# Piece order, replicated bias lines and the queue of the first weights in a two-layer encoder trunk

## The chip, the core and the metric

The kernel runs on one core of a Trainium2 chip. The metric is the device time of one execution in microseconds. Its engines are TensorE (PE; PEld is its weight load), VectorE (DVE), ScalarE (ACT), GpSimd (POOL) and SyncE (SP). Each has its own queue of instructions, and they meet at semaphores. SP does nothing here but issue transfers; ACT can issue them too.

## The reference

Sequence 1024, width 1024, two layers, all float32. Layer 0 joins two mixers: A is sliding-window attention with sinks and a relative bias, B is stick-breaking attention. Layer 1 has mixer C: attention over the own chunk of 64 and eight previous ones, with a bias per head and clipped distance. After each mixer comes a norm, then a mixture of experts (top group, then top 2), then a norm.

```python
def c_mixer(x, w_in, w_out, rel_table):
    q, k, v = jnp.split(x @ w_in, 3, axis=-1)
    y = chunk_band_attention(q.reshape(b, s, C_HEADS, HEAD_DIM), ...)
    return y @ w_out
# inside chunk_band_attention, for each chunk of queries
dist = qi[:, None] + left - kj[None, :]
idx = jnp.clip(dist, -(CHUNK - 1), C_REL_CLIP) + (CHUNK - 1)
bias = rel_table[:, idx]
sc = jnp.einsum('bqhd,bshd->bhqs', qc, kc) * scale + bias
p = jax.nn.softmax(sc, axis=-1)
```

The bias depends on key position minus query position alone. So one line per head holds all of it, and each row (query) of a bias tile is that line shifted by one element.

## The kernel before, in words

The program is a row of phases: load, then for each layer attention, mixer_out, route, experts and combine. A barrier stands between phases.

**Load.** SP fetches x in 8 tiles of 512 KB. PE transposes each tile in two groups of four 128x128 blocks, ACT evicts a group as the high part (x_hi, split_hi), DVE subtracts for the low part (x_lo, split_lo). Meanwhile DVE builds the two bias lines in SBUF: line_a with 8 partitions (heads) of 384, line_c with 16 partitions of 768. ACT issues the two bias tables, then the weights of the first three projection jobs (fetch_job), and, ahead of its fifth eviction, the lines to DRAM.

**Attention.** Work goes in pairs of heads. Layer 0 has 4 pairs of mixer A and 4 of B, layer 1 has 8 of C. Each pair has 8 steps, one for each tile of 128 queries. Step t of a pair has as many key blocks as the window allows: at most 2 for A, t + 1 for B, min(t, 4) + 1 for C. The projections of the next pair are cut into pieces and stand between the steps. A job is Q, K or V of one pair, has two halves of 512 columns (g), and each half two parts of 12 matmuls (128x512). A piece is one such part. All pieces after the first three jobs write the same PSUM bank, so a half waits until the one before has been kept by ACT and DVE.

PE's order in a step s is: the scores of step s + 1; pieces[s][0]; the transposes of the probabilities, blocks 0 to 3 of both heads ("low"); at a pair's first step also the values; pieces[s][1]; where there are more than four blocks the rest of the transposes ("high"); the product with the values of step s - 1 (apply). Low and high of one head use the same bank, so high waits until ACT (keep_turned, L641) has copied low out. FULL, EACH, OTHER and NONE say how many pieces stand at the two places in each of the 8 steps. FULL serves three B pairs of layer 0 and seven pairs of layer 1; it has 12 pieces.

**The queues around it.** SP's order in attention is fetch_bias(0), which waits for the lines in DRAM, then the weight fetches of the jobs (each waits until its buffer has been split), with a fetch_bias among them. Three raw weight buffers exist; jobs 3 and later all use buffer 0. ACT and DVE split a job's weights (split_w, L659 and L329) after the job two before it has been kept. In ACT's order split_w(4) stands ahead of the first exponential, and in DVE's ahead of the first lower, which is the operation that adds the bias (L772) and frees the scores' banks.

Each bias tile is 128 partitions by 256 (A) or 640 (C). Its rows are read from DRAM as overlapping windows of one line, one element further for each partition, and are stored mirrored; lower reads them backwards.

Of the kernel before, what the change touches and what calls it, by code (L numbers as in the profile page):

```python
# [8 lines left out]
F32 = mybir.dt.float32  # L9
# [131 lines left out]
FULL = [(1, 0)] * 4 + [(1, 1)] * 4  # L141
# [34 lines left out]
def build(nc, x, ab_w_in, ab_w_out, ab_sinks, t5_bias, c_w_in, c_w_out, c_rel_bias, ln_gain, ln_bias,  # L176
          moe_w_group, moe_b_group, moe_w_router, moe_b_router, moe_w_gate, moe_w_up, moe_w_down, out):
    ctx = ExitStack()
    with ctx:
# [9 lines left out]
        lines_a_dram = nc.dram_tensor("bias_lines_a", [8, LINE_A], F32)  # L189
        lines_c_dram = nc.dram_tensor("bias_lines_c", [16, LINE_C], F32)  # L190
        lines_a, lines_c = lines_a_dram.ap(), lines_c_dram.ap()

        def bias_rows(line_dram, length, head, width):

            return bass.AP(line_dram, head * length + length - P - width + 1, [[1, P], [1, width]])
# [93 lines left out]
        def fetch_job(eng, layer, i):  # L289
            slot = LAYERS[layer].slot[i]  # L290
            for c0, w, at in LAYERS[layer].jobs[i].cols:
                eng.dma_start(w_raw[slot].rearrange("p (c n) -> p c n", c=CH)[:, :, at:at + w],
                             w_in_of[layer].rearrange("(p c) n -> p c n", c=CH)[:, :, c0:c0 + w]
                             ).then_inc(raw_in_of[layer][slot], 16)
# [43 lines left out]
        def load():  # L338
# [9 lines left out]
            @block.sync  # L348
            def _(sp):
                for t in range(TILES):  # L350
                    sp.dma_start(rows_all[:, t, :], x[0, t * P:(t + 1) * P, :]).then_inc(x_in[t], 16)
                sp.dma_start(sinks[:], ab_sinks[0:1, :].to_broadcast([P, 8])).then_inc(sink_in, 16)
                sp.wait_ge(sink_in, 16)
# [20 lines left out]
            @block.scalar  # L374
            def _(act):
                with nc.allow_non_contiguous_dma(reason="32 x 8 table, once"):
                    act.dma_start(t5_tab[0:8, :], t5_bias.rearrange("b h -> h b")).then_inc(tab_in, 16)
                act.dma_start(rel_tab[0:16, :], c_rel_bias[0]).then_inc(tab_in, 16)
                for i in range(3):
                    fetch_job(act, 0, i)  # L380
                for g in range(2 * TILES):
                    if g == 4:

                        act.wait_ge(line_ready, 1)
                        act.dma_start(lines_a, line_a[0:8, :]).then_inc(lines_a_out, 16)
                        act.dma_start(lines_c, line_c[0:16, :]).then_inc(lines_c_out, 16)
                    act.wait_ge(turned, g + 1)
                    split_hi(act, cols_of(x_hi, g % 2, g // 2), by_chunk(g % 4)).then_inc(hi_kept, 1)

            @block.vector  # L390
            def _(dve):


                dve.wait_ge(tab_in, 32)
                edges = [m for m in range(384) if m == 0 or t5_bucket(m - 255) != t5_bucket(m - 256)] + [384]
                for a, b in zip(edges, edges[1:]):
                    k = t5_bucket(a - 255)
                    dve.tensor_copy(line_a[0:8, LINE_A - b:LINE_A - a], t5_tab[0:8, k:k + 1].to_broadcast([8, b - a]))
                dve.tensor_copy(line_c[0:16, 384:768], rel_tab[0:16, 319:320].to_broadcast([16, 384]))
                dve.tensor_copy(line_c[0:16, 65:384], rel_tab[0:16, 0:319])  # L400
                dve.tensor_copy(line_c[0:16, 0:65],
                                rel_tab[0:16, 0:1].to_broadcast([16, 65])).then_inc(line_ready, 1)
                for g in range(2 * TILES):
                    dve.wait_ge(hi_kept, g + 1)
                    split_lo(dve, cols_of(x_lo, g % 2, g // 2), by_chunk(g % 4),
                             cols_of(x_hi, g % 2, g // 2)).then_inc(lo_kept, 1)
# [12 lines left out]
        def attention(layer):  # L419
# [94 lines left out]
            def _(sp):  # L514
                def fetch_bias(n):
                    pair = plan.pairs[n]
                    if n == 0:
# [3 lines left out]
                    for h in range(2):  # L521
                        head = pair.p + 4 * h if pair.kind == "a" else 2 * pair.p + h
                        rows = (bias_rows(lines_a_dram, LINE_A, head, width) if pair.kind == "a" else
                                bias_rows(lines_c_dram, LINE_C, head, width))
                        sp.dma_start(bias[n % 2][h], rows).then_inc(bias_in[n % 2], 16)

                fetch_bias(0)
                for n in range(len(plan.pairs)):
                    for at, i in enumerate(plan.fills[n]):
                        sp.wait_ge(lo_ready, i if plan.slot[i - 1] == plan.slot[i] else 1)  # L530
                        fetch_job(sp, layer, i)
                        if at == 0 and n + 1 < n_soft:
                            fetch_bias(n + 1)
                sp.wait_ge(proj_done, 2 * len(plan.jobs))
# [197 lines left out]
            def _(dve):  # L732
# [29 lines left out]
                def lower(s, h):  # L762
                    pair, t = plan.at(s)
                    nk = pair.blocks[t] * P
                    dve.wait_ge(s_ready[h], s + 1)
# [3 lines left out]
                    if t == 0 and pair.kind == "a":  # L769
# [3 lines left out]
                                             in1=bias[pair.n % 2][h][:, 0:nk][:, ::-1], scale=-1.0, scalar=3.0e38,  # L773
# [71 lines left out]
            def _(pool):  # L845
                chain = Chain(pool, pool_seq)
                for n in range(n_soft):
                    pool.wait_ge(bias_in[n % 2], 32 * (n // 2 + 1))
                    first = CHUNK if n_a else 0
                    for h in range(2):  # L850
                        if first:
                            pool.memset(bias[n % 2][h][0:CHUNK, width - first:width], NEG)
                        pool.memset(bias[n % 2][h][0:CHUNK, 0:CHUNK], NEG)
                        ins = pool.memset(bias[n % 2][h][CHUNK:P, width - first - CHUNK:width], NEG)
# [957 lines left out]
```

## Time and profile before

| | |
|---|---|
| median of 3 runs | 2671.53 us (2670.46 to 2675.71) |
| the profiled execution | 2675.71 us |
| its span | 2673.9 us |
| PE busy | 2286.0 us, 85% |
| DVE busy | 1812.6 us, 68% |
| ACT busy | 1420.5 us, 53% |
| POOL busy | 581.5 us, 22% |
| mean granted TensorE clock | 0.926 |

Busy is the time in which an engine ran an instruction. The profiled execution is the slowest of the three, so the median is 4.2 us under it. The load phase ends at 30.0 us, attention of layer 0 fills the time up to about 435 us, and that of layer 1 runs from about 1310 to 1795 us; the experts take most of the rest.

### The profile page before, as it was taken

To read this page: it belongs to the slowest core of one execution; us is meant where nothing else is said; L and a number is where in the kernel's file an instruction comes from. 1 tells how busy PE (TensorE), PEld (TensorE's weight loads), DVE (VectorE), ACT (ScalarE), POOL (GpSimd) and SP (SyncE) were. 2 spreads that over 40 slices of the span, in tenths; PEclk is the share of its full clock that TensorE was granted. 3 is DMA by queue.
4 is the path that set the end of the run, shared out by engine and by line. 5 is a ranking of instruction groups with operands and counts; after the bars stand their busy time and mean duration, and the time that the engine had idled before them with its cause. 6 is when DMAs were issued, how large, how long until landed. Compare 5 with 4: busy or idle time off the path is not lost. (4 is left out here: it accounts for less than half of the span.)

```text
span 2673.9 us, 35450 instructions
## 1 busy us (share of the span) xinstructions
PE 2286.0 (85%) x12564; PEld 1862.1 (70%) x12564; DVE 1812.6 (68%) x2399; ACT 1420.5 (53%) x1705; POOL 581.5 (22%) x448
## 2 busy tenths in 40 slices
PE   7999997936999999992599999979649999999950
PEld 5767876835888887881478788868538888888840
DVE  3565556366888898885645455554458988889848
ACT  2454444215777777772344444442227777777732
POOL 0002332122232222322400000001212233232216
PEclk9999998958999999996699999999769999999985
DMA  3110012325999999996211111023329999999953
GB/s 111 29 29 28 29 32 82 111 110 214 369 367 367 373 369 367 372 353 231 75 42 38 39 35 43 27 66 111 145 91 366 377 379 379 372 370 360 361 221 144
DMA packets 125138, 533.52 MB, mean 200 GB/s; under 512 B 35904, under 2 KB 75864, under 8 KB 98408
## 3 DMA queue, kind: packets, MB, share of 16 engines
q1 hardware_dynamic: 102096, 496.86, 49.7%
q0 software_dynamic: 18432, 33.60, 3.4%
q10 hardware_dynamic: 4504, 1.66, 0.3%
q8 instruction: 66, 1.08, 0.2%
q14 instruction: 40, 0.33, 0.0%
HBM read 515.21 MB, written 50.39 MB: 212 GB/s over the span
## 5 line engine op out<-in xcount | busy, mean ns | idle before, releaser
L329 DVE TENSOR_TENSOR arena<-arena,arena 128x2048 fp32r<-128x2048 f32 (+1 forms) x454 | 946.4, 2119 | 98.6 <-ACT arena L1574 80.5
L1574 ACT CAST arena<-arena 128x2048 fp32r<-128x2048 f32 x380 | 705.0, 1918 | 183.6 <-PE psum L1368 103.8
L1368 PE MATMUL psum<-arena,arena 128*128 128x512 f32 x3072 | 737.2, 396 | 8.1 <-DVE arena L329 8.1
L1368 PEld LDWEIGHTS psum<-arena,arena 128*128 128x128 f32 x3072 | 571.8, 190 | 124.0 <-issue 5.6
L551 PE MATMUL psum<-arena,arena 128*128 128x512 f32 x2016 | 510.7, 405 | 5.9 <-ACT arena L659 5.8
L551 PEld LDWEIGHTS psum<-arena,arena 128*128 128x128 f32 x2016 | 375.2, 192 | 100.7 <-issue 11.6
L1379 PE MATMUL psum<-arena,arena 128*128 128x512 f32 x1536 | 367.6, 396 | 9.5 <-DVE arena L329 9.4
L1379 PEld LDWEIGHTS psum<-arena,arena 128*128 128x128 f32 x1536 | 288.4, 190 | 83.6 <-DVE arena L329 24.0
L320 PE MATMUL psum<-ident,arena 128*128 128x128 f32 x1024 | 160.4, 301 | 154.1 <-POOL arena L910 73.3
L329 DVE TENSOR_TENSOR arena<-psum,arena 128x512 fp32r<-128x512 f32 (+1 forms) x186 | 161.3, 873 | 172.8 <-ACT arena L1589 67.0
L320 PEld LDWEIGHTS psum<-ident,arena 128*128 128x128 f32 x1024 | 148.0, 198 | 181.0 <-POOL arena L910 82.9
L688 ACT ACTIVATE arena<-arena,arena 128x640 f32<-128x640 f32 (+4 forms) x192 | 120.0, 626 | 194.7 <-DVE arena L772 148.7
L1428 POOL COPY arena<-slot_rows 128x1 int32 (+1 forms) x64 | 62.9, 983 | 604.7 <-DMA expert_rows<-arena,arena 554.9
L994 PE MATMUL psum<-arena,arena 128*128 128x512 f32 x768 | 183.2, 396 | 8.1 <-ACT arena L325 6.3
L641 ACT COPY arena<-psum 128x512 f32<-128x512 f32 (+3 forms) x288 | 120.0, 466 | 129.9 <-PE psum L582 129.7
L994 PEld LDWEIGHTS psum<-arena,arena 128*128 128x128 f32 x768 | 143.6, 190 | 38.6 <-issue 6.8
L1431 POOL DMA_INDIRECT arena<-x_rows,arena x64 | 144.6, 2259 | 54.8 <-POOL arena L1428 53.1
L910 POOL TENSOR_TENSOR arena<-arena,arena 128x1024 f32<-128x1024 f32 x32 | 85.8, 2681 | 313.2 <-DVE arena L906 312.0
L582 PE MATMUL psum<-ident,arena 128*128 128x128 f32 x888 | 132.5, 280 | 23.2 <-POOL arena L876 9.2
L582 PEld LDWEIGHTS psum<-ident,arena 128*128 128x128 f32 x888 | 107.5, 143 | 52.2 <-POOL arena L876 12.1
L604 PE MATMUL psum<-arena,arena 128*64 128x128 f32 x1776 | 129.4, 287 | 0.0
L772 DVE CUSTOM_DVE_ANT_0 arena<-psum,arena 128x640 f32<-128x640 f32 (+3 forms) x192 | 104.9, 572 | 35.2 <-PE psum L570 34.5
(143 smaller groups left out, 1910.6 us busy)
## 6 DMA issues: line engine op xcount, KB each, us to landing
arena<-in_moe_w_gate SPq DMA_DIRECT2D x64, 2048.0 KB, 10.7
arena<-in_moe_w_up SPq DMA_DIRECT2D x64, 2048.0 KB, 8.6
arena<-in_moe_w_down SPq DMA_DIRECT2D x64, 2048.0 KB, 8.8
arena<-expert_rows SPq DMA_DIRECT2D x16, 1024.0 KB, 13.0
x_rows<-arena SPq DMA_DIRECT2D x24, 512.0 KB, 2.8
arena<-x_rows SPq DMA_DIRECT2D x24, 512.0 KB, 6.5
arena<-in_c_w_in SPq DMA_DIRECT2D x24, 512.0 KB, 4.1
arena<-in_x SPq DMA_DIRECT2D x16, 512.0 KB, 7.2
```

Of the source, the lines that this page charges most:

```text
L320: m = pe.transpose(dst_bank[:, j * P:(j + 1) * P], rows[:, c0 + j:rows.shape[1]:stride], ident[:])
L329: return eng.tensor_tensor(tile, src, high.bitcast(F32), ALU.subtract)
L551: mm = pe.matmul(job_bank(i, g), w[:, c * P:(c + 1) * P], xs[:, c, half_cols(g)], start=(a == 0), stop=(a == 23))
L582: mm = pe.transpose(bank(B_TURN + h)[:, (b - 4 * g) * P:(b - 4 * g + 1) * P], probs_of(s, h)[:, b * P:(b + 1) * P], ident[:])
L604: mm = pe.matmul(bank(B_OUT)[DH * h:DH * (h + 1), (t % 4) * P:(t % 4 + 1) * P], v_r[pair.kv][:, (kt + b) * P + DH * h:(kt + b) * P + DH * ...
L641: copy(probs_t[s % 2][h][:, a:b], bank(B_TURN + h)[:, 0:b - a]).then_inc(t_copied[h], 1)
L688: act.activation(probs_a[s % 2][h][:, 0:ahead + nk], biased[h][:, 0:ahead + nk], ACT.Exp, bias=low[s % 2][h], scale=-1.0, accum_out=rowsum ...
L994: return pe.matmul(bank(2 * (t % 2) + half), ys[:, c, t * P:(t + 1) * P], w[:, c, half * BANK:(half + 1) * BANK], start=(k == 0 and c == 0 ...
L1368: mm = pe.matmul(bank(o), cs[:, c * P:(c + 1) * P], ws[:, c * FF:(c + 1) * FF], start=(k == 0 and c == 0), stop=(k == 2 and c == CH - 1))
L1379: mm = pe.matmul(bank(B_Y + s), hs[:, c * P:(c + 1) * P], ws[:, c * D + s * BANK:c * D + (s + 1) * BANK], start=(k == 0 and c == 0), stop= ...
L1431: pool.indirect_dma_start(out=rows[b], out_offset=None, in_=x1_dram, in_offset=bass.IndirectOffsetOnAxis(ap=token[b], axis=0), bounds_chec ...
L1574: act.copy(w_hi[w][:, cols], self.raw[w][:, cols]).then_inc(hi_ready[w], 1)
```

## The change

Four things are done at once. FULL has its eight entries in the other order: two pieces in each of the first four steps of a pair, one in each of the last four. The bias lines are no longer mirrored, and each is written to DRAM 128 times, so that row q of a head starts at its own copy; the tile is read with a row step of m - 1 elements, and lower and the masks on POOL read it forwards. The weights of the first three jobs are issued by SP behind x instead of by ACT. The replicated line_c is written by SP in the attention phase of layer 0, behind fetch_bias(0), and line_a by ACT at its old place.

```diff
-FULL = [(1, 0)] * 4 + [(1, 1)] * 4
+FULL = [(1, 1)] * 4 + [(1, 0)] * 4
...
-        def bias_rows(line_dram, length, head, width):
-
-            return bass.AP(line_dram, head * length + length - P - width + 1, [[1, P], [1, width]])
+        lines_a = nc.dram_tensor("bias_lines_a", [8, P * LINE_A], F32).ap()
+        lines_c = nc.dram_tensor("bias_lines_c", [16, P * LINE_C], F32).ap()
...
             def _(sp):
...
+                for i in range(3):
+                    fetch_job(sp, 0, i)
...
             def _(act):
...
-                for i in range(3):
-                    fetch_job(act, 0, i)
...
-                        act.dma_start(lines_a, line_a[0:8, :]).then_inc(lines_a_out, 16)
-                        act.dma_start(lines_c, line_c[0:16, :]).then_inc(lines_c_out, 16)
+                        act.dma_start(lines_a.rearrange("h (q m) -> h q m", m=LINE_A),
+                                      line_a[0:8, :].unsqueeze(1).to_broadcast([8, P, LINE_A])
+                                      ).then_inc(lines_a_out, 16)
...
-                        rows = (bias_rows(lines_a_dram, LINE_A, head, width) if pair.kind == "a" else
-                                bias_rows(lines_c_dram, LINE_C, head, width))
-                        sp.dma_start(bias[n % 2][h], rows).then_inc(bias_in[n % 2], 16)
+                        m = dram.shape[1] // P
+                        rows = dram[head:head + 1, P - 1:P - 1 + P * (m - 1)]
+                        sp.dma_start(bias[n % 2][h], rows.rearrange("o (q k) -> (o q) k", k=m - 1)[:, 0:width]
+                                     ).then_inc(bias_in[n % 2], 16)
...
                 fetch_bias(0)
+                if layer == 0:
+                    sp.dma_start(lines_c.rearrange("h (q m) -> h q m", m=LINE_C),
+                                 line_c[0:16, :].unsqueeze(1).to_broadcast([16, P, LINE_C])
+                                 ).then_inc(lines_c_out, 16)
...
-                                             in1=bias[pair.n % 2][h][:, 0:nk][:, ::-1], scale=-1.0, scalar=3.0e38,
+                                             in1=bias[pair.n % 2][h][:, off:off + nk], scale=-1.0, scalar=3.0e38,
```

SP's queue before, from the load phase to the fetches of the first pair. arena_51 is x's buffer, arena_54 to arena_56 are the three raw weight buffers, arena_360 and arena_361 a pair's two bias tiles.

```order
L351 DMA arena_51<-in_x 128x1024 x8
L352 DMA sinks<-in_ab_sinks 128x8
L1778 UNCONDITIONAL_BRANCH
L513 UNCONDITIONAL_BRANCH
L525 DMA arena_360<-bias_lines_a 128x256
L525 DMA arena_361<-bias_lines_a 128x256
L292 DMA arena_54<-in_ab_w_in 128x8x64 x2
```

The same stretch of the change, where the bias tiles are arena_359 and arena_360 and line_c in SBUF is arena_52:

```order
L346 DMA arena_51<-in_x 128x1024 x8
L347 DMA sinks<-in_ab_sinks 128x8
L287 DMA arena_54<-in_ab_w_in 128x8x128
L287 DMA arena_55<-in_ab_w_in 128x8x64 x2
L287 DMA arena_56<-in_ab_w_in 128x8x128
L1783 UNCONDITIONAL_BRANCH
L509 UNCONDITIONAL_BRANCH
L522 DMA arena_359<-bias_lines_a 128x256
L522 DMA arena_360<-bias_lines_a 128x256
L527 DMA bias_lines_c<-arena_52 2048x1x768
L287 DMA arena_54<-in_ab_w_in 128x8x64 x2
```

Four weight fetches now stand behind x, and the write of 2048 rows of 768 stands between the first bias tiles and the fetch of job 3.

PE's queue before, in a late step (t of 4 or more) of layer 1. L551 are the pieces, L582 the transposes (x4 the low group of one head, a single one the high group), L604 apply.

```order
L570 MATMUL psum<-arena_8514,arena_8508 128x320 x2
L551 MATMUL psum<-arena_49,arena_8504 128x512 x8
L551 MATMUL psum<-arena_50,arena_8504 128x512 x4
L582 MATMUL psum<-ident,arena_8525 128x128 x4
L582 MATMUL psum<-ident,arena_8526 128x128 x4
L551 MATMUL psum<-arena_50,arena_8504 128x512 x4
L551 MATMUL psum<-arena_49,arena_8506 128x512 x8
L582 MATMUL psum<-ident,arena_8525 128x128
L582 MATMUL psum<-ident,arena_8526 128x128
L604 MATMUL psum<-arena_8531,arena_8516 64x128
```

The same kind of step of the change, where L555 are the pieces, L586 the transposes and L608 apply:

```order
L574 MATMUL psum<-arena_8515,arena_8509 128x320 x2
L555 MATMUL psum<-arena_49,arena_8504 128x512 x8
L555 MATMUL psum<-arena_50,arena_8504 128x512 x4
L586 MATMUL psum<-ident,arena_8526 128x128 x4
L586 MATMUL psum<-ident,arena_8527 128x128 x4
L586 MATMUL psum<-ident,arena_8526 128x128
L586 MATMUL psum<-ident,arena_8527 128x128
L608 MATMUL psum<-arena_8532,arena_8517 64x128
```

The piece between the low and the high transposes has gone to an early step of the pair, where there is no high group.

## Rows read from the trace of the kernel before

**Rows 1.** Windows: stretch and length, busy us per engine, clock, DMA share, GB/s.

```profile
224.90:263.57 38.67, 38.67 (x280) 31.74 (x278) 20.73 (x15) 16.76 (x30) 13.13 (x10) 1.00 0.10 28
1374.40:1401.50 27.10, 27.10 (x196) 22.26 (x194) 16.24 (x40) 11.36 (x23) 0.58 (x4) 1.00 0.23 64
1765.00:1770.00 5.00, 4.16 (x40) 3.24 (x40) 4.07 (x13) 2.78 (x8) 0.00 (x0) 1.00 0.01 3
```

**Rows 2.** Timeline of the load phase: start, us, engine line, idle before and releaser.

```profile
1.81 14.95 ACTq L292 DMA_DIRECT2D arena<-in_ab_w_in  x4
...
7.54 1.97 PE L320 MATMUL psum<-ident,arena 128*128 128x128 f32 x8 [0.31 <-DMA arena<-in_x]
...
9.92 0.17 DVE L401 COPY arena<-arena 16x65 f32<-16x65 f32 x1
16.79 1.28 ACT L325 ACT_TABLE_LOAD   x1 [16.79 <-issue]
...
18.70 3.27 DVE L329 TENSOR_TENSOR arena<-psum,arena 128x512 fp32r<-128x512 f32 x5 [8.61 <-ACT arena L325]
...
25.55 4.49 DVE L329 TENSOR_TENSOR arena<-psum,arena 128x512 fp32r<-128x512 f32 x7 [0.16 <-ACT arena L325]
```

**Rows 3.** Timeline of a late step of layer 1.

```profile
1387.22 1.03 PE L582 MATMUL psum<-ident,arena 128*128 128x128 f32 x8
...
1387.85 1.07 ACT L641 COPY arena<-psum 128x512 f32<-128x512 f32 x2 [0.77 <-PE psum L582]
...
1388.01 3.00 PE L551 MATMUL psum<-arena,arena 128*128 128x512 f32 x12
...
1390.85 0.39 PE L582 MATMUL psum<-ident,arena 128*128 128x128 f32 x2
...
1391.16 1.09 PE L604 MATMUL psum<-arena,arena 128*64 128x128 f32 x16
1391.54 1.04 ACT L659 CAST arena<-arena 128x1024 fp32r<-128x1024 f32 x1
```

**Rows 4.** Timeline of layer 1's last step, which has no pieces.

```profile
1789.47 1.09 PE L582 MATMUL psum<-ident,arena 128*128 128x128 f32 x8
...
1790.81 0.33 PE L582 MATMUL psum<-ident,arena 128*128 128x128 f32 x1 [0.24 <-ACT arena L641]
...
1791.29 0.33 PE L582 MATMUL psum<-ident,arena 128*128 128x128 f32 x1 [0.16 <-ACT arena L641]
...
1791.55 0.88 PE L604 MATMUL psum<-arena,arena 128*64 128x128 f32 x12
```

**Rows 5.** Timeline of PE and PEld between one half and the next.

```profile
79.61 0.60 PE L582 MATMUL psum<-ident,arena 128*128 128x128 f32 x4
...
81.18 2.59 PEld L551 LDWEIGHTS psum<-arena,arena 128*128 128x128 f32 x12 [0.26 <-DVE arena L748]
...
213.75 0.44 PE L604 MATMUL psum<-arena,arena 128*64 128x128 f32 x4
...
215.01 3.02 PE L551 MATMUL psum<-arena,arena 128*128 128x512 f32 x12
```

**Rows 6.** Windows: a load of x and weights, and the loads of w_out.

```profile
10.00:15.00 5.00, 0.00 (x0) 0.00 (x0) 0.09 (x1) 0.00 (x0) 0.00 (x0) 1.00 1.04 385
385.00:393.00 8.00, 7.05 (x78) 5.13 (x74) 3.65 (x5) 3.69 (x11) 1.82 (x3) 1.00 1.04 237
```

**Rows 7.** Timeline of the start of layer 0's attention.

```profile
55.65 1.04 ACT L659 CAST arena<-arena 128x1024 fp32r<-128x1024 f32 x1
...
57.98 0.55 SPq L292 DMA_DIRECT2D arena<-in_ab_w_in  x1
...
66.09 1.05 ACT L659 CAST arena<-arena 128x1024 fp32r<-128x1024 f32 x1 [9.40 <-PE psum L551]
...
69.53 0.72 PE L570 MATMUL psum<-arena,arena 64*128 64x256 f32 x6 [3.06 <-DVE arena L772]
```

**Rows 8.** DMA issues from 57 to 63 us: KB each, us from issue to landing.

```profile
arena<-in_ab_w_in SPq DMA_DIRECT2D x1, 512.0 KB, 4.2
```

More of the change, by code:

```diff
@@ L186, in build @@
         o_dram = nc.dram_tensor("expert_rows", [PAIRS, D], F32).ap()
-        lines_a_dram = nc.dram_tensor("bias_lines_a", [8, LINE_A], F32)
-        lines_c_dram = nc.dram_tensor("bias_lines_c", [16, LINE_C], F32)
-        lines_a, lines_c = lines_a_dram.ap(), lines_c_dram.ap()
-        def bias_rows(line_dram, length, head, width):
-            return bass.AP(line_dram, head * length + length - P - width + 1, [[1, P], [1, width]])
+        lines_a = nc.dram_tensor("bias_lines_a", [8, P * LINE_A], F32).ap()
+        lines_c = nc.dram_tensor("bias_lines_c", [16, P * LINE_C], F32).ap()
         ident = sb("ident", [P, P])
@@ L287, in build, with fetch_job @@
         w_out_of = (ab_w_out[0], c_w_out[0])
-        def fetch_job(eng, layer, i):
+        def fetch_job(sp, layer, i):
             slot = LAYERS[layer].slot[i]
             for c0, w, at in LAYERS[layer].jobs[i].cols:
-                eng.dma_start(w_raw[slot].rearrange("p (c n) -> p c n", c=CH)[:, :, at:at + w],
+                sp.dma_start(w_raw[slot].rearrange("p (c n) -> p c n", c=CH)[:, :, at:at + w],
                              w_in_of[layer].rearrange("(p c) n -> p c n", c=CH)[:, :, c0:c0 + w]
@@ L397, in _ @@
                     k = t5_bucket(a - 255)
[L398 to L401, printed above, removed]
+                    dve.tensor_copy(line_a[0:8, a:b], t5_tab[0:8, k:k + 1].to_broadcast([8, b - a]))
+                dve.tensor_copy(line_c[0:16, 0:384], rel_tab[0:16, 319:320].to_broadcast([16, 384]))
+                dve.tensor_copy(line_c[0:16, 384:703], rel_tab[0:16, 318::-1])
+                dve.tensor_copy(line_c[0:16, 703:768],
                                 rel_tab[0:16, 0:1].to_broadcast([16, 65])).then_inc(line_ready, 1)
@@ L516, in fetch_bias @@
                     pair = plan.pairs[n]
+                    dram = lines_a if pair.kind == "a" else lines_c
                     if n == 0:
@@ L533, in _ @@
                             fetch_bias(n + 1)
+                if layer == 0:
+                    sp.wait_ge(lines_c_out, 16)
                 sp.wait_ge(proj_done, 2 * len(plan.jobs))
@@ L764, in lower @@
                     nk = pair.blocks[t] * P
+                    off = width - nk
                     dve.wait_ge(s_ready[h], s + 1)
@@ L851, in _ @@
                         if first:
-                            pool.memset(bias[n % 2][h][0:CHUNK, width - first:width], NEG)
-                        pool.memset(bias[n % 2][h][0:CHUNK, 0:CHUNK], NEG)
-                        ins = pool.memset(bias[n % 2][h][CHUNK:P, width - first - CHUNK:width], NEG)
+                            pool.memset(bias[n % 2][h][0:CHUNK, 0:first], NEG)
+                        pool.memset(bias[n % 2][h][0:CHUNK, width - CHUNK:width], NEG)
+                        ins = pool.memset(bias[n % 2][h][CHUNK:P, 0:first + CHUNK], NEG)
                     ins.then_inc(bias_ready, 1)
```

## The prediction, made before the changed kernel ran

> **What bounds the kernel now.** I read the busy share by slices first, then windows over the two attention phases, then the timeline of the first 70 us, then the timeline of single steps. TensorE is the busiest engine, and in the steps that carry projection work it never idles: the stretch of four late steps has 27.10 us of PE work in 27.10 us in layer 1, and 38.67 in 38.67 in layer 0 [rows 1]. So there PE sets the time, and any new wait of PE lands in the total at its full size. The start is different: PE, DVE and ACT stand idle until 16.8 us, because ACT issues four weight fetches that take it 14.95 us before it can load its table and evict the first transposes [rows 2].
>
> The change has four parts: the order of the projection pieces (FULL), the replicated bias lines in DRAM, the move of three weight fetches from ACT's queue to SP's, and the removal of the reversed read.
>
> **1. FULL.** The same 12 pieces of 12 matmuls run per pair, so PE's work is unchanged; what changes is what they cover. Steps 4 to 7 of a pair have more than four key blocks, so their transposes come in a low group of four blocks and a high group, through the same bank; "high" waits until ACT has copied "low" out. Before, a second piece lies between the two. In a late step of layer 1 the low group starts at 1387.22, ACT copies from 1387.85 for 1.07 us, and PE spends 1388.01 to 1390.85 in the piece and finds the bank free: low to next is 0.79, high to next 1391.16 - 1390.85 = 0.31, 1.10 us in all [rows 3]. After, steps 4 to 7 have one piece, ahead of the low group, and nothing between. The trace of before shows this situation once undisturbed, in the last step of the last pair, which carries no pieces: low starts 1789.47, the high transposes start 1790.81 and 1791.29, each behind ACT's copy, and the next work starts 1791.55, so 2.08 us [rows 4]. The wait is 2.08 - 1.10 = 0.98 us.
> Count: layer 1 has 7 FULL pairs x 4 steps x 0.98 = 27.4 us. Layer 0 has 3 FULL pairs x 4 steps, where the high group grows from one block to four; eight transposes take PE 0.79 us, like the low group of rows 3, and the first head's can run while ACT copies the second's: the second head starts no earlier than 1791.29 - 1789.47 = 1.82 us after the low group, so at four blocks the wait is about 1.82 + 0.40 - 0.79 - 0.79 = 0.64 us. I take 0.8 as mean: 12 x 0.8 = 9.6 us.
> In step 7 the V half now ends before the low group, and the split of the next weights (ACT, 1.04 us [rows 3]) runs in front of ACT's copy. It ends about 1.1 us after the piece, against 0.5 us at which the copy would have begun: +0.6 us for the 8 pairs that have a next job to split, 4.8 us.
> All pieces write one bank. With two pieces per early step a half ends with every step, and the next waits until ACT and DVE have kept it. At 79.61 to 81.18 this takes 1.57 us from the next operation's start and PE just catches it [rows 5]. In step 1 to 2 of a pair PE has only 215.01 - 213.75 = 1.26 us of other work [rows 5]: 0.3 us x 10 pairs = 3.0 us. Steps 0, 2 and 3 have over 1.6 us.
> Sum of FULL: 27.4 + 9.6 + 4.8 + 3.0 = 44.8 us. Bounds: 0 if ACT's copy were hidden, which rows 4 speak against, and 60 if the gaps also brought PE down to the lower clock for part of the time. In layer 1's last pair a stretch with 0.84 us of idle PE in 5 us kept a granted clock of 1.00 [rows 1], so I take nothing for it. Early steps give nothing back, since they had no idle time.
>
> **2. The start.** ACT no longer issues weights. It is free once its two small fetches are issued, at 1.8 us, so its table load hides before x lands. PE has four groups of transposes done by 9.5 us, DVE builds the lines until 10.09 and is then the first late thing [rows 2]; its 16 splits took 30.04 - 18.70 = 11.34 us. So the phase ends at about 21.4 instead of 30.04: a gain of 8.7 us, if the rest keeps up. The three weights come behind x in SP's queue and, at the 385 GB/s of 10 to 15 us [rows 6], land with it by about 18 us.
>
> **3. The replicated lines.** The bias lines of mixer A (write A below) are 8 x 128 x 384 x 4 B = 1.57 MB from 8 partitions, those of mixer C (write C) 16 x 128 x 768 x 4 B = 6.29 MB from 16 partitions, where before 12 and 48 KB went. Their source is the point. Loads on all partitions run at 385 GB/s, but the w_out loads, each on 64 partitions, run at 237 GB/s with the DMA engines just as busy (1.03 to 1.04) [rows 6]. So a transfer on few partitions keeps 16 engines occupied and moves less. For 16 partitions the trace has no row. Fast end: no loss, 385 GB/s, 16.3 us. Slow end: in proportion to partitions from 237, 59 GB/s, 107 us. I take the geometric mean of 237 (the nearest row) and 59, 118 GB/s, 53 us, and for 8 partitions half that rate, 59 GB/s, 27 us.
> The Trainium skill (SBUF — State Buffer, "Door 1: The DMA port swizzle") says that DMA reaches SBUF through 16 ports, that partitions 0 to 63 reach only 8 of them and 0 to 15 only 4 at some 27 GB/s each; the 237 GB/s here are near the 218 it gives for 64. By it the two writes would take about 58 and 29 us, and the forecast would rise by some 7 us.
> Who waits: ACT issues A at about 10.2 us; it starts moving about 1.3 us later (an estimate: 512 KB take 4.2 us to land [rows 8], of which 1.4 are data at 385 GB/s, and I count half of the rest ahead of them), takes 27, and shares 8 engines with x and the weights (3 us): 41 us. SP's fetch_bias(0) waits for it, and behind it in SP's queue stand C (start about 43.5, end about 97) and then W3, the fetch of job 3, which reaches SBUF at L = about 100. The bias itself is not late.
> Before, ACT split W3 at 55.65, SP issued W4 2.33 us later (57.98), it landed in 4.2, and ACT split it at 66.09, 3.44 us ahead of PE's restart at 69.53 [rows 7, 8]. This chain now hangs on L: PE restarts at L + 2.33 + 4.2 + 3.44 = L + 10. With L = 100 that is 110 against 69.5: +40.5 us. This replaces the gain of part 2 (which is spent waiting), it isn't added to it. The cover ends at L = 51; from there each microsecond counts. Fast end: A done at about 22, C from 24 to 40, L = 43: no wait, and the 8.7 us are kept. Slow end: L = 180, +121 us.
>
> **4. The reads.** The bias rows are as long as before, 128 per fetch. The forward read changes only DVE's own operation, and wherever projection work runs DVE's time is hidden by PE's full queue [rows 1]. I take 0, and at most 3 us either way.
>
> Sum against the profiled execution (2675.71, span 2673.9): 44.8 + 40.5 = 85.3, so 2761.0. The median of the runs is 2671.53, 4.2 lower, so 2756.8; I say **2757**.
>
> **The rivals.**
> - The replication runs at full rate (fast end): the start gains 8.7 and FULL still costs 44.8: 2671.5 + 36.1 = 2707.6. For it: the source bytes could be read from one partition as fast as each engine can go, and the 64-partition rows are writes into SBUF, not reads. Against it: those rows are the only ones with few partitions and they are slow. 0.17. The rule of the Trainium skill (SBUF — State Buffer, the port swizzle) speaks against it too.
> - FULL is hidden (PE's high group doesn't wait because ACT copies sooner), the start is late: 2671.5 + 40.5 = 2712. Rows 4 against it. 0.07.
> - The rate falls in proportion to partitions (the slow end): PE restarts at 190 instead of 69.5, and 2671.5 + 121 + 44.8 = 2837. For it, that half the partitions gave 0.62 of the rate; against it, that this is not yet a half. 0.05.
> - The other side: ACT's freed queue decides. The load phase loses 8.7 us, and it wins if L stays under 51 and the wait ahead of the high group is under 0.2 us a step (40 x 0.2 = 8); then 2663 to 2670. It needs both full rate and a copy that overlaps. Nothing in rows 4 or 6 points there. 0.05.
> The forecast has 0.66.
>
> **How the numbers follow.** A measurement here can tell about 0.2%, 5 us. Its own range, with C between 45 and 65 us and FULL between 35 and 55, is 2735 to 2785. To leave out no more than 2 in 10 it must reach down over the first two rivals: 2697 to 2785. Faster comes from the last rival alone, 0.05; same 0.01; slower 0.94.
>
> **What would show it.** The windows from 45 to 95 us should show a DMA share near 1 at about 120 GB/s. PE should be idle from about 55 to 110 us, and SP should issue the fetch of job 4 at about 102. ACT's first cast should start near 5.5 us and the last split of x_lo end near 21. In the late steps the high transposes should carry waits on ACT L645 (L641 of before) of a few tenths, some 80 of them; if PE is still full there, step 1 fails. If W3 lands before 51 us, step 3 fails. The granted clock should be full in the late steps.

## The result, and the profile after

The changed kernel takes 2769.19 us in the median of 4 runs (2765.73 to 2771.34), against 2672.18 us before (2670.46 to 2675.71, with one run more than the table further up has): a ratio of 1.0357, 95% interval 1.034 to 1.0373. The forecast was 2757 in a range of 2697 to 2785. The profiled execution took 2767.64 us with a span of 2765.9, which is 92.0 us over the span of before.

Where the 92.0 us are can be read from the value transposes (L591 before, L595 after), which stand once in every pair that projects values and so mark the pairs. The first of them comes at 75.20 us before and at 129.34 after, 54.1 later. The three distances that a FULL pair of layer 0 sets grow from 59.64, 60.94 and 58.44 to 63.17, 64.31 and 61.27, together 9.7. The seven of layer 1, from 1358.13 to 1756.19 before and from 1422.34 to 1849.26 after, grow by 28.9. What is left, -0.7, is spread over the rest. So the loss has two parts of 54 and 39 us and nothing else.

The timeline of the changed kernel's start (start, us, engine and line, idle before it and its releaser) shows the first part:

```profile
1.81 1.28 ACT L320 ACT_TABLE_LOAD   x1 [1.81 <-issue]
...
5.64 29.31 SPq L287 DMA_DIRECT2D arena<-in_ab_w_in  x4
...
9.85 0.82 ACTq L380 DMA_DIRECT2D bias_lines_a<-arena  x1
...
14.86 5.63 DVE L324 TENSOR_TENSOR arena<-psum,arena 128x512 fp32r<-128x512 f32 x9 [0.16 <-ACT arena L320]
...
35.62 1.04 ACT L663 CAST arena<-arena 128x1024 fp32r<-128x1024 f32 x1 [16.12 <-PEq L1783]
...
36.71 35.42 PE L555 MATMUL psum<-arena,arena 128*128 128x512 f32 x144 [17.84 <-ACT arena L663]
...
45.35 0.81 SPq L522 DMA_DIRECT2D arena<-bias_lines_a  x2
...
46.22 0.67 SPq L527 DMA_DIRECT2D bias_lines_c<-arena  x1
46.93 57.70 SPq L287 DMA_DIRECT2D arena<-in_ab_w_in  x2
...
113.55 1.04 ACT L663 CAST arena<-arena 128x1024 fp32r<-128x1024 f32 x1 [51.66 <-DMA arena<-in_ab_w_in]
...
115.88 7.71 SPq L287 DMA_DIRECT2D arena<-in_ab_w_in  x3
...
120.00 1.04 ACT L663 CAST arena<-arena 128x1024 fp32r<-128x1024 f32 x1 [5.40 <-DMA arena<-in_ab_w_in]
...
123.44 1.01 PE L574 MATMUL psum<-arena,arena 64*128 64x256 f32 x6 [50.82 <-DVE arena L777]
```

ACT is free from 1.81 us instead of 16.79, and the splits of x end at 20.49 instead of 30.04 [rows 2]. But SP sits in its four weight issues until 34.95, and the barrier at the end of the phase (L1783) waits for it: ACT goes on at 35.62, and PE's projections begin at 36.71, where they began at 31.45 before. Then the write of line_c, issued at 46.22, holds job 3's weights back until 113.55. From there it takes 2.33 us to the next issue, as before [rows 7], 4.12 to the next split, in which the next weights land (before, this split came 8.11 us after the issue, because it waited for PE and not for the weights), and 3.44 to PE's restart, again as before. PE restarts at 123.44 instead of 69.53 and sat idle for 50.82 us.

The windows of the same stretch (busy us of PE, PEld, DVE, ACT, POOL; granted clock; DMA share; GB/s), the first of them with the write of line_a alone, the others with that of line_c:

```profile
30.00:35.00 5.00, 0.00 (x0) 0.00 (x0) 0.00 (x0) 0.00 (x0) 0.00 (x0) 0.50 0.48 56
...
50.00:60.00 10.00, 10.00 (x46) 8.28 (x45) 2.61 (x3) 2.13 (x3) 0.23 (x2) 1.00 0.94 100
60.00:70.00 10.00, 10.00 (x46) 8.29 (x45) 0.69 (x1) 0.60 (x1) 0.00 (x0) 1.00 0.93 99
70.00:80.00 10.00, 2.62 (x16) 1.85 (x14) 0.00 (x0) 0.00 (x0) 0.00 (x0) 0.81 0.94 100
```

With line_c's write the DMA engines are 93% busy and move 100 GB/s, where all-partition loads moved 385 [rows 6]. Its row among the DMA issues has the time from issue to landing:

```profile
bias_lines_c<-arena SPq DMA_DIRECT2D x1, 6144.0 KB, 65.0
```

The second part is in the late steps. This is one in the changed kernel, step 4 of layer 1's first pair:

```profile
1454.47 1.03 PE L586 MATMUL psum<-ident,arena 128*128 128x128 f32 x8
...
1455.11 1.07 ACT L645 COPY arena<-psum 128x512 f32<-128x512 f32 x2
...
1455.75 0.33 PE L586 MATMUL psum<-ident,arena 128*128 128x128 f32 x1 [0.24 <-ACT arena L645]
...
1456.23 0.33 PE L586 MATMUL psum<-ident,arena 128*128 128x128 f32 x1 [0.16 <-ACT arena L645]
...
1456.49 1.10 PE L608 MATMUL psum<-arena,arena 128*64 128x128 f32 x16
```

It is much the picture of [rows 4], now in 40 steps, with one block in the high group in layer 1 and up to four in layer 0. From the low group to the next work it takes 2.02 us, where [rows 3] had 1.10 beside the piece. The table of PE's waits counts them, before and after (engine, line and what it waited for: us, times, longest):

```profile
PE psum L582 <- ACT arena L641: 8.7, 10, 2.3
```

```profile
PE psum L586 <- ACT arena L645: 27.1, 81, 2.3
PE psum L574 <- DVE arena L777: 54.5, 6, 50.8
```

The wait on ACT grows by 18.4 us, about half of the 38.6 that the pairs lost. The other half shows as busy time, since transposes that stand alone or next to a gap overlap less with their neighbours: two single ones have 0.33 us each, where the two together had 0.39, and PE's busy time in the whole kernel is 2304.8 us, and 2302.2 with FULL alone, against 2279 to 2290 in the traces with the old order of FULL.

### The profile page after: what moved, and what is told of

It reads as the page before. It is cut to its first block and busy times, and to the rows that moved or that the text cites. A ratio compares the mean times of both kernels' runs of the same rounds, so it can differ in the third digit from the quotient of the medians.

```text
span 2765.9 us, 35451 instructions
## 1 busy us (share of the span) xinstructions
PE 2304.8 (83%) x12564; PEld 1860.9 (67%) x12564; DVE 1811.8 (66%) x2399; ACT 1423.3 (51%) x1705; POOL 584.0 (21%) x448
## 5 line engine op out<-in xcount | busy, mean ns | idle before, releaser
L555 PE MATMUL psum<-arena,arena 128*128 128x512 f32 x2016 | 510.9, 405 | 22.8 <-ACT arena L663 20.6
L555 PEld LDWEIGHTS psum<-arena,arena 128*128 128x128 f32 x2016 | 375.3, 192 | 119.1 <-ACT arena L663 21.2
L315 PE MATMUL psum<-ident,arena 128*128 128x128 f32 x1024 | 160.2, 300 | 145.1 <-POOL arena L915 73.4
L1433 POOL COPY arena<-slot_rows 128x1 int32 (+1 forms) x64 | 55.6, 869 | 590.0 <-DMA expert_rows<-arena,arena 555.2
L645 ACT COPY arena<-psum 128x512 f32<-128x512 f32 (+3 forms) x288 | 120.5, 465 | 112.4 <-PE psum L586 111.3
L586 PE MATMUL psum<-ident,arena 128*128 128x128 f32 x888 | 143.6, 286 | 41.1 <-ACT arena L645 27.1
L574 PE MATMUL psum<-arena,arena 64*128 64x320 f32 (+5 forms) x1056 | 117.3, 343 | 55.7 <-DVE arena L777 54.5
L586 PEld LDWEIGHTS psum<-ident,arena 128*128 128x128 f32 x888 | 107.2, 143 | 81.6 <-ACT arena L645 47.0
L574 PEld LDWEIGHTS psum<-arena,arena 64*128 64x128 f32 x1056 | 82.1, 191 | 80.8 <-DVE arena L777 54.2
```

The costliest lines, as they stand in the source:

```text
L315: m = pe.transpose(dst_bank[:, j * P:(j + 1) * P], rows[:, c0 + j:rows.shape[1]:stride], ident[:])
L555: mm = pe.matmul(job_bank(i, g), w[:, c * P:(c + 1) * P], xs[:, c, half_cols(g)], start=(a == 0), stop=(a == 23))
L574: done[h] = pe.matmul(psum[:, at:at + w], qs[b][own, t * P:(t + 1) * P], ks[kv][own, k0 + a:k0 + a + w], start=(k == 0), stop=(k == 2))
L586: mm = pe.transpose(bank(B_TURN + h)[:, (b - 4 * g) * P:(b - 4 * g + 1) * P], probs_of(s, h)[:, b * P:(b + 1) * P], ident[:])
L645: copy(probs_t[s % 2][h][:, a:b], bank(B_TURN + h)[:, 0:b - a]).then_inc(t_copied[h], 1)
```

## The experiments

All ratios are against runs of the kernel before on the same chip. The traces differ by up to 5.7 us in the stretch of mixer A's pairs (128.4 to 134.1 us between two marks, with the same program there), so the sums below are taken from marks around the stretch in question.

**FULL alone.**

```diff
-FULL = [(1, 0)] * 4 + [(1, 1)] * 4
+FULL = [(1, 1)] * 4 + [(1, 0)] * 4
```

> The kernel before with FULL alone reordered to two pieces in steps 0 to 3 and one in steps 4 to 7. Theory (high transposes wait for ACT's copy of the low ones): the distance between the value transposes of two pairs grows as in the changed kernel, 57.27 to 61.37 us in layer 1 and about 3.2 us per FULL pair in layer 0, 38.6 us in all, so about 2711. Rival (the whole loss comes from the start, and the pair lengths of the changed kernel come from the forward read or the new bias rows): under 2676.

Measured: 2711.43 us (2710.78 to 2711.70), ratio 1.0144 (1.0126 to 1.0161). The five middle distances of layer 1 are 61.3 to 61.4 us and those of layer 0 63.18, 64.31 and 61.26, to 0.1 us those of the changed kernel, and so is PE's wait:

```profile
PE psum L582 <- ACT arena L641: 27.0, 81, 2.3
```

So the second part is FULL's alone; the forward reads and the new bias tiles have no share in it.

**The other parts without FULL.**

```diff
 # the changed kernel, with
-FULL = [(1, 1)] * 4 + [(1, 0)] * 4
+FULL = [(1, 0)] * 4 + [(1, 1)] * 4
```

> The changed kernel with FULL in its old order. Theory (the write of line_c stands ahead of job 3's weights on SP): PE restarts at 123.4 instead of 69.5 us and nothing else changes, +54 us, about 2726. Rival (the two parts cover each other's waits): clearly less than 54. Rival (the reads or the bias tiles cost something in every pair): more than 57, and pairs longer than 57.27 us in layer 1.

Measured: 2725.99 us (2724.83 to 2731.39), ratio 1.0205 (1.0186 to 1.0224). PE restarts at 123.61 us and the middle marks of layer 1 are 57.27 apart as before. The two parts add up: 1.44% and 2.05% make 3.5%, and the whole was 3.57%, which is the same within the intervals.

**One piece late, at the other place.** The number of pieces in each step is that of the changed kernel, but in steps 4 to 7 the piece stands between the low and the high transposes.

```diff
-FULL = [(1, 0)] * 4 + [(1, 1)] * 4
+FULL = [(1, 1)] * 4 + [(0, 1)] * 4
```

> The kernel before with FULL = two pieces in steps 0 to 3 and one in steps 4 to 7, at the second place (between low and high) instead of the first. The number of pieces per step is that of the changed kernel. Theory (what costs is that nothing stands between low and high): the waits on ACT's copy vanish, layer 1's pairs lengthen by under 1 us, layer 0's by 1 to 3 us since the low group now waits for POOL: 2675 to 2685. Rival (what costs is the crowding of the early steps): as the first of these, near 2711.

Measured: 2687.08 us (2682.07 to 2692.85), ratio 1.0048 (1.0032 to 1.0065), a little over my figure of 2675 to 2685. In layer 1 the middle marks are 58.10 us apart: 0.83 over before and 3.3 under the changed kernel. There the place of the piece is 3.3 of the 4.1 us, and the crowding of the early steps, with what else goes with it, 0.8. In layer 0, where I expected 1 to 3 us a pair, each lost 4.2 to 4.3. The place doesn't help there, since the low group now stands right behind the scores and waits for POOL, as the table of waits shows:

```profile
PE psum L582 <- POOL arena L876: 15.0, 19, 2.7
PE psum L582 <- ACT arena L641: 11.6, 22, 2.3
```

Before, PE waited 9.2 us in 10 times for POOL there, so the waits for POOL are 5.8 of the 12.6 us that the three pairs lost. Another 4.5 are the clock. In the last step of each of these pairs PE stands twice, for 0.48 and 1.19 us in the first of them, and its next piece runs at a granted clock of 0.63 in the mean, so for the most part at the lower of the two levels (1.2 and 2.4 GHz):

```profile
256.15 0.66 PE L582 MATMUL psum<-ident,arena 128*128 128x128 f32 x4 [0.48 <-POOL arena L876]
258.00 0.66 PE L582 MATMUL psum<-ident,arena 128*128 128x128 f32 x4 [1.19 <-POOL arena L876]
258.41 4.58 PE L551 MATMUL psum<-arena,arena 128*128 128x512 f32 x12
```

In the three pairs this piece takes 4.58, 4.55 and 4.32 us, where it takes 3.00 in the other steps. In the late steps of the changed kernel, whose longest stops are 0.81 and 0.16 us, the granted clock stayed at 1.00 (1454 to 1480 us). The marks of layer 0 are 63.94, 65.12 and 62.59 apart, longer than the changed kernel's. So one piece can't cover both gaps of a late step: ahead of the low group it covers POOL's subtraction, behind it ACT's copy. The order of before has one for each.

**The weights on SP, nothing else.**

```diff
 # load phase, SP
                 sp.dma_start(sinks[:], ab_sinks[0:1, :].to_broadcast([P, 8])).then_inc(sink_in, 16)
+                for i in range(3):
+                    fetch_job(sp, 0, i)
 # load phase, ACT
-                for i in range(3):
-                    fetch_job(act, 0, i)
```

> The kernel before with the fetches of the first three jobs moved from ACT's queue to SP's behind x, lines as small as before. Theory (ACT is only held by its own issues): ACT casts from about 6.3 us, the phase ends about 9 us sooner, about 2663. Rival (SP's issues are held by its full queue and the barrier waits for SP instead): gain under 4 us, 2668 to 2672, with SP's last issue after 22 us.

Measured: 2664.29 us (2661.11 to 2666.65), ratio 0.9965 (0.9953 to 0.9977): a third of a per cent faster than before. Its timeline:

```profile
5.57 11.28 SPq L292 DMA_DIRECT2D arena<-in_ab_w_in  x4
...
13.97 6.30 DVE L329 TENSOR_TENSOR arena<-psum,arena 128x512 fp32r<-128x512 f32 x10 [0.16 <-ACT arena L325]
...
60.95 0.62 PE L570 MATMUL psum<-arena,arena 64*128 64x256 f32 x6 [3.06 <-DVE arena L772]
```

SP is held for 11.28 us by the same four issues, but done at 16.85, ahead of DVE's last split at 20.27. PE restarts at 60.95, 8.58 sooner than [rows 7]. In the changed kernel the same issues took 29.31 us. In that phase it differs from this run by the size of line_a's write alone (line_c's is left out there), so it is the write of line_a beside them that slows them.

**The big write alone.** The kernel with the weights on SP, and line_c written 128 times to a tensor that nothing reads. Only waits for its end, late in layer 0, come with it.

```diff
                 fetch_bias(0)
+                if layer == 0:
+                    sp.dma_start(wide_c.rearrange("h (q m) -> h q m", m=LINE_C),
+                                 line_c[0:16, :].unsqueeze(1).to_broadcast([16, P, LINE_C])
+                                 ).then_inc(wide_out, 16)
```

> The kernel before with the first weights issued by SP and one more transfer: line_c written 128 times to a DRAM tensor that nothing reads, at the place in SP's queue where the changed kernel has it (behind the first bias tiles, ahead of job 3's weights). line_a stays short. Theory (PE's restart hangs on the end of this write, and in the changed kernel the write of line_a delayed its start to 46.2 us): it starts near 21.5, takes 65, W3 lands near 89 and PE restarts near 99 us, so 38 us behind the kernel with the weights on SP, about 2702. Rival (line_a's write only ran beside other waits): as with both writes, about 2726.

Measured: 2703.27 us (2699.85 to 2707.77), ratio 1.0099 (1.0079 to 1.012). The write is issued at 21.22, lands 66.0 us later, and PE restarts at 98.82:

```profile
98.82 1.01 PE L577 MATMUL psum<-arena,arena 64*128 64x256 f32 x6 [41.24 <-DVE arena L780]
```

So of the 53.9 us at the start, 29.3 come with this write alone (98.82 - 69.53, after the gain of 8.6 is spent) and 24.6 from the write of line_a, which moved its issue from 21.2 to 46.2.

**The same 16 lines on other partitions.** Heads on partitions 0, 4, 8 .. 60 instead of 0 to 15. The number of partitions, the bytes and the rows are the same; table and line are now built on 64 partitions, of which every fourth is sent.

```diff
-                                 line_c[0:16, :].unsqueeze(1).to_broadcast([16, P, LINE_C])
+                                 line_c[0:64:4, :].unsqueeze(1).to_broadcast([16, P, LINE_C])
```

> The changed kernel with FULL in its old order and line_c built on partitions 0, 4, 8 .. 60 instead of 0 to 15, so that the 6.29 MB write reads from 16 partitions as before but further apart. Theory (neighbouring partitions share a port of SBUF; by the Trainium skill, SBUF - State Buffer, Door 1, these 16 reach 8 ports instead of 4): the rate doubles from 100 to about 200 GB/s, the write takes about 33 us instead of 65, PE restarts near 92 us, about 2694. Rival (the rate goes by the number of partitions, or by what one engine draws from one partition): no change, 65 us, 2726. Rival (DRAM limits the write): no change.

Measured: 2700.44 us (2696.16 to 2703.95), ratio 1.0092 (1.0073 to 1.0111). The write took 33.8 us instead of 65, at twice the rate, and PE restarted at 92.43, as expected; the total is 6 us over the 2694 that I gave, in a trace whose mixer A stretch was the longest of all (134.1 us).

```profile
bias_lines_c<-arena SPq DMA_DIRECT2D x1, 6144.0 KB, 33.8
...
50.00:60.00 10.00, 10.00 (x46) 8.28 (x45) 2.61 (x3) 1.62 (x3) 0.13 (x1) 1.00 0.95 199
```

A rate in proportion to the partitions, a limit of one DMA engine on one partition and a limit of DRAM at 100 GB/s all fall with this. What the partitions share with their neighbours is what counts. That is what the Trainium skill says (SBUF — State Buffer, "Door 1: The DMA port swizzle": 4 ports for partitions 0 to 15, at some 27 GB/s each; these 16 reach 8), and its 109 GB/s for four ports and 218 for eight are 9% over the 100 and 199 seen here.

**The source in DRAM.** The 48 KB line goes to DRAM once, and the write reads it there.

```diff
+                        act.dma_start(short_c, line_c[0:16, :]).then_inc(short_out, 16)
 ...
+                    sp.wait_ge(short_out, 16)
-                                 line_c[0:16, :].unsqueeze(1).to_broadcast([16, P, LINE_C])
+                                 short_c.unsqueeze(1).to_broadcast([16, P, LINE_C])
```

> The changed kernel with FULL in its old order, in which the 6.29 MB write takes its source from a 48 KB copy of line_c in DRAM instead of from SBUF. Theory (the read out of few SBUF partitions is slow): the write runs at 200 to 400 GB/s, 16 to 32 us, PE restarts between 75 and 91 us, 2677 to 2694. Rival (writing to 16 streams in DRAM is slow): 65 us as before and 2726.

Measured: 2688.83 us (2685.35 to 2690.71), ratio 1.0049 (1.0031 to 1.0067). The write took 23.8 us, 264 GB/s in the mean:

```profile
60.00:70.00 10.00, 10.00 (x46) 8.29 (x45) 0.69 (x1) 0.60 (x1) 0.00 (x0) 1.00 0.99 308
...
bias_lines_c<-short_lines_c SPq DMA_DIRECT2D x1, 6144.0 KB, 23.8
```

308 GB/s in this window, into the same 16 streams: DRAM's side was not the limit. PE restarted at 81.92, still 12.4 us after the kernel before, since the write of line_a stood ahead of it as in the changed kernel.

**The big write in ACT's queue.**

```diff
 # attention of layer 0: out of SP's queue, and first in ACT's
+                if layer == 0:
+                    act.dma_start(lines_c.rearrange("h (q m) -> h q m", m=LINE_C),
+                                  line_c[0:16, :].unsqueeze(1).to_broadcast([16, P, LINE_C])
+                                  ).then_inc(lines_c_out, 16)
```

> The changed kernel with FULL in its old order and the write of line_c issued by ACT at the start of the attention phase instead of by SP ahead of job 3. Theory (the cost is the place in SP's queue alone): W3 lands soon after its issue near 45 us, PE restarts near 70 to 75, 2672 to 2677. Rival (the DMA engines serve the two queues packet by packet, and each packet of the slow write takes about 0.45 us): W3 needs 128 packets per engine and lands 50 us or more after its issue, 2715 or more. I hold the rival for the likelier, since in the changed kernel the first weights crawled beside line_a.

Measured: 2723.14 us (2720.68 to 2724.63), ratio 1.0181 (1.0164 to 1.0198), only 0.24% under the kernel with the write on SP. The weights, now in another queue, still waited for the write's end:

```profile
39.35 0.63 ACTq L709 DMA_DIRECT2D bias_lines_c<-arena  x1
...
52.94 9.81 SPq L287 DMA_DIRECT2D arena<-in_ab_w_in  x2
...
109.79 1.04 ACT L659 CAST arena<-arena 128x1024 fp32r<-128x1024 f32 x1 [43.22 <-DMA arena<-in_ab_w_in]
```

The write landed at 109 us (69.6 after its issue), the weights at 109.8, and PE restarted at 119.60, 4.0 us sooner than with the write on SP, which was issued 6.8 us later. So the place in SP's queue is not needed for the delay; the slow write on the shared engines is enough. How it delays a transfer of another queue shows in the packets between 75 and 100 us, when q10 (ACT's) had the write and q1 (SP's) job 3's weights, in packets, MB and share of the 16 engines:

```profile
DMA packets 1619, 2.69 MB, mean 108 GB/s; under 512 B 810, under 2 KB 810, under 8 KB 1619
q10 hardware_dynamic: 809, 2.49, 94.1%
q1 hardware_dynamic: 810, 0.21, 3.6%
```

The engines take turns packet by packet: as many of one queue as of the other, though a packet of the write has 3072 bytes and takes 0.46 us (94.1% of 16 x 25 us over 809), and one of the weights has 256. Job 3's weights are 2048 packets of 256 bytes, 128 for each engine, and the write, of 128 packets for each engine itself, had about 108 of them left when they were issued. So they could not be through much before the write was.

**DVE's lines behind the splits.** The weights on SP, and DVE builds the lines behind its 16 splits instead of ahead of them (the block of copies moved below the loop, ACT's two sends too).

> The kernel before with the first weights issued by SP, and the bias lines built by DVE and sent by ACT behind the 16 splits of x instead of ahead of them. Theory (after the move DVE's line building, until 10.1 us, is the next late thing of the load phase): 2 to 3 us more than the move alone gives, about 2660. Rival (then x's arrival or the clock sets the end of the phase): no more than 0.5 us over the move alone.

Measured: 2664.03 us (2663.05 to 2670.09), ratio 0.9962 (0.9947 to 0.9976). The move alone had 0.9965, so my theory gained nothing and the rival is right, though for another reason than it gave: the phase is as long as DVE's work, and I only moved 3 us from its head to its tail. The lines end at 20.93 and ACT's sends at 21.61, where the last split ended at 20.27, and PE restarts at 61.69 instead of 60.95.

```profile
10.77 7.37 DVE L329 TENSOR_TENSOR arena<-psum,arena 128x512 fp32r<-128x512 f32 x12 [0.16 <-ACT arena L325]
18.06 2.27 DVE L400 COPY arena<-arena 8x165 f32<-8x165 f32 x31
```

**The lines on POOL.**

```diff
 # the load phase, from DVE's block to POOL's, for every copy
-                    dve.tensor_copy(line_a[0:8, LINE_A - b:LINE_A - a], t5_tab[0:8, k:k + 1].to_broadcast([8, b - a]))
+                    pool.tensor_copy(line_a[0:8, LINE_A - b:LINE_A - a], t5_tab[0:8, k:k + 1].to_broadcast([8, b - a]))
```

> The kernel before with the first weights issued by SP, the bias lines built by POOL instead of DVE, and sent by ACT behind its last eviction. Theory (DVE's work, 3 us of lines and 11.3 us of splits, sets the end of the load phase once ACT is free): the last split ends near 18 us, the phase 2 us sooner than with the weights moved alone, about 2662. Rival (the phase then ends with x's last tile, POOL or ACT's sends): the same as the move alone, 2664.

ACT's sends stand behind its last eviction here too. Measured: 2659.69 us (2657.53 to 2665.54), ratio 0.9942 (0.9926 to 0.9959). POOL, idle there, needs 5.1 us for what takes DVE 3, and nobody waits for it. DVE's splits end at 18.06 and PE restarts at 57.54 us, 12.0 sooner than in the kernel before and 3.4 sooner than with the weights moved alone. Of these 3.4 the splits' end gives 2.2; the rest lies in PE's first projections, which took 34.55 us here and 35.75 there with the same program, and is not the lines'.

```profile
7.10 4.11 POOL L379 COPY arena<-arena 8x165 f32<-8x165 f32 x31 [3.99 <-DMA arena<-in_c_rel_bias]
...
10.80 7.26 DVE L329 TENSOR_TENSOR arena<-psum,arena 128x512 fp32r<-128x512 f32 x12 [0.16 <-ACT arena L325]
...
57.54 0.71 PE L568 MATMUL psum<-arena,arena 64*128 64x256 f32 x6 [3.06 <-DVE arena L770]
```

This version is faster than both kernels; against the move alone the intervals overlap, and only the traces tell the two apart.

## Why the prediction was right, and where it was not

The sign, the two places and their order of size came out; two terms were mis-sized in opposite directions, and one step each of parts 1, 2 and 3 was wrong. Step by step:

- **FULL, the wait ahead of the high group: right.** 0.98 us was read from the one step of before that had no piece; measured 2.02 - 1.10 = 0.92. The last step with the V split takes 1477.82 - 1475.24 = 2.58, which is 0.56 over the others (0.6 said):

```profile
1475.24 1.03 PE L586 MATMUL psum<-ident,arena 128*128 128x128 f32 x8
...
1477.82 1.31 PE L608 MATMUL psum<-arena,arena 128*64 128x128 f32 x20
```

- **FULL as a sum: 44.8 said, 38.6 measured (28.9 and 9.7).** Layer 1's pairs lost 4.1 us in the mean instead of 4.8. The sentence that failed is "Early steps give nothing back, since they had no idle time": a piece right behind the low group of an early step costs less than the same piece in a late one. Before, the late piece took 1390.85 - 1388.01 = 2.84 us [rows 3]; after, an early step with four transposes takes 0.35 + 2.93 us to the next operation, where it took 0.53 without the piece, so the piece adds 2.75. Four of these are 0.4 us a pair, so some 4 us in the ten pairs, the largest part of the 6.2. The wait of 0.92 instead of 0.98 us makes 1.7 in layer 1's 28 steps. The bank handoff cost 0.21 (1496.52 - 1495.05 = 1.47 against 1.26), not 0.3, which is about 1 us in all.

```profile
1491.77 0.60 PE L586 MATMUL psum<-ident,arena 128*128 128x128 f32 x4
1492.12 3.00 PE L555 MATMUL psum<-arena,arena 128*128 128x512 f32 x12
1495.05 0.44 PE L608 MATMUL psum<-arena,arena 128*64 128x128 f32 x4
...
1496.52 3.02 PE L555 MATMUL psum<-arena,arena 128*128 128x512 f32 x12
```

  In layer 0 the mean wait was well sized: in its first FULL pair the steps 4 to 7 wait 0.93, 0.80, 0.71 and, the split left out, 0.59 us longer than before beside the piece, 0.76 in the mean (0.8 said). Two pairs lost 3.5 and 3.4 us where 3.2 + 0.6 + 0.3 = 4.1 was said, and the last, with no split behind it, 2.8; the early pieces make 0.4 of each difference here too.
- **The start: the gain is there, the phase's end was wrong.** The splits ended at 20.49 (21.4 said). But the condition "if the rest keeps up" did not hold: SP's own issues ran until 34.95 beside the write of line_a, and the barrier waited for them. It cost nothing here, because the fetch of the bias tiles, and line_c's write behind it, waited for line_a until 45.35 anyway. Alone, the move gave 8.58 us at PE's restart, against 8.7 said.
- **The replication: right in kind, 13 us short.** The rate was put at 118 GB/s by a geometric mean of a row and a bound, so how near it came is in part luck; it was 100, and the write took 65.0 us instead of 53. line_a ran at 56 GB/s, near the 59 said, but was done at 45.3 instead of 41, having shared its engines with the weights. W3 landed at 113.5 instead of 100, and PE restarted 9.9 us behind it, as the chain of [rows 7, 8] said. The sum of the chain was 40.5 and is 53.9. The sentence by the Trainium skill's port map (the section named at the spread lines) had 58 and 29 us and was nearer; the doubled rate of the spread lines agrees with that map.
- **Who waits: not the reason given.** I put the delay down to the place in SP's queue alone. With the write in ACT's queue the total was the same within 0.24%: the packets of both queues take turns on the same engines, and that is enough to hold the weights.
- **The reads: right.** The bias operation takes 821 ns for 640 columns before and after, and layer 1's middle pairs with the old order of FULL are 57.27 us long with either reading.
- **The signs to look for.** DMA share 0.94, waits on L645 81 in place of the 10 of before, the last split of x_lo at 20.5, a granted clock of 1.00 in the late steps (1454 to 1480 us): as said. ACT's first cast started at 6.26 us (5.5 said). The windows had 100, not 120 GB/s, and SP issued the fetch of job 4 at 115.9 instead of 102. PE was idle from 72.6 and not from 55, since the barrier, which waited for SP's issues, let its first projections begin only at 36.71, and until 123 instead of 110.

The two errors, -6.2 in FULL and +13.4 at the start, make +7.2, and with -0.5 elsewhere the forecast of 85.3 was 6.7 short of the span's 92.0. That they partly cancel is luck. The median is 12.4 over the forecast: 4.2 more come from the step from the profiled execution to the median of before, which was the slowest of its runs, and 1.5 because the profiled one of the changed kernel lies under its own median.

## What to carry to other kernels

A transfer from few neighbouring partitions can fill every DMA engine's time at a quarter of the rate (100 GB/s from 16 of them here). Where a small source must be copied out many times, go through DRAM, or read overlapping rows from one short copy, as the kernel before does. When filler work is moved between two waits of an engine, count which wait each piece covers and not how many pieces there are: a step with two gaps needs two pieces. And a transfer issued from a compute engine's queue can hold that engine while earlier transfers move (14.95 us for four issues here), so the first loads belong to an engine that has nothing else to do, and behind which no barrier waits.

## What the runs showed of the hardware

- Reading the same 6.29 MB out of 16 SBUF partitions ran at 99 to 100 GB/s from partitions 0 to 15, at 199 to 202 from partitions 0, 4 .. 60, and at up to 308 from a copy in DRAM. From partitions 0 to 7 the 1.57 MB of line_a ran at 56, with a DMA share of 0.48.
- The same four weight issues held their engine 14.95 us on ACT beside x, 11.28 on SP behind x, and 29.31 on SP with the slow write of line_a in ACT's queue. I had counted issues as free for an engine with nothing else to do, and a barrier made them count.
- A slow write in one queue delays a fetch in the other queue, because their packets take turns: 809 packets of 3072 bytes and 810 of 256 in the same 25 us, and weights issued at 52.94 landed at 109.8 with the write.
- After idle time PE's first piece took longer than the 3.02 us of the full clock, and how much longer did not follow from the length of the pause: 4.46 and 4.60 us after 3.06 us of idle time (before, and the weights on SP), 4.36 after 6.82 (source in DRAM), 5.49 after 20.73 (spread lines), 4.20 after 41.24 (the big write alone), 5.33 after 42.30 (the write in ACT's queue), 4.40 after 50.82 (the changed kernel) and 5.25 after 51.99 (the other parts without FULL).
- In steps that PE otherwise filled, stops of 0.48 and 1.19 us with 0.66 us of transposes between them were followed by a piece at a granted clock of 0.63, which took 4.58 us instead of 3.00.
